# GLA heads: the attention's differences and factors two slots sooner, and the prompt's state product in the buffer of the rows of v

## The chip, the cores and the metric

One NeuronCore of a Trainium2 chip runs the whole kernel. The metric is the device time of one execution in microseconds (us), as the median of several runs. The time of one profiled execution is given beside it where it is used.

## The reference, cut to what matters

The kernel computes one inference step of a two-layer trunk for a prompt of 256 rows and 8 samples of 4 rows, 288 columns in all. Layer 0 has four GLA heads and four mLSTM heads, layer 1 is a Mamba-2 mixer. The change lies in the GLA heads of layer 0, in chunks of 64 rows:

```
gate = log_sigmoid(ag @ gla_w_a2 + gla_b_a) / 16
b = cumsum(gate, axis=1)                       # within a chunk
mid, b_last = b[:, c // 2], b[:, -1]
o_inter = (q * exp(b)) @ s
att = (q * exp(b - mid)) @ (k * exp(mid - b))^T   # masked
o = o_inter + att @ v
s_new = exp(b_last) * s + (k * exp(b_last - b))^T @ v
```

The **differences** below are the arguments of these exponentials (b - mid, b_last - b, and the ones between chunks). The **factors** are their exponentials multiplied by q or k. The **prompt's state product** is the last line for the prompt, which starts from a state of zeros; it is stored as the output `gla_p`.

## The kernel before

The large matmuls are projections: a weight tile of 256 columns is read in four units of 512 KB, and each unit is 24 matmuls of 128x288 on PE (fp32 split into a high and a low part, three products). A group of four units is a **slot**. A GLA head has six slots (q, k, two of v, two of the gate z), an mLSTM head eight. What I call unit (i, j) is unit j of slot i of the head at hand.

Four engines work on a unit in turn, each with a ring of four buffers. SP loads `w_raw` once `w_lo` of four units before is made. ACT copies it to `w_hi` (L126) once PE is done with the unit four places before. DVE forms `w_lo` (L132). PE multiplies (L145 to L147) and waits for `w_lo`. So while PE runs unit (i, j), ACT and DVE prepare unit (i+1, j), and PE has at most four finished units ahead of it.

The work of a head runs in two turns. In its own turn (q0 of that head) the projections are made and evacuated by ACT into `proj` (L968), and DVE and ACT prepare the attention in between the units: `v_gla_differences` (DVE, into `factors`, the tile DD), the exponentials `a_e0` (ACT, L974 and L975), `v_gla_factors` (DVE), `v_stacks` (DVE, sums for the samples). In the next turn, beside the next head's projections, the attention itself runs after slots 0 to 3 (`t_att`, `t_krows`, `t_pv`, `t_rms` on PE, with `a_part` and `v_part`), and the 16 updates of the samples' states run in slots 4 and 5: PE multiplies two of them after each unit (L888) into four rotating banks, and DVE adds them into `state` (L1276) after the `w_lo` of that unit. The order of each engine is that of the program. Semaphores carry the waits.

In the loops of DVE and ACT the calls stand at fixed units: the differences behind unit (4, 1), the exponentials behind (4, 3), the factors behind (5, 1), the stacks behind (5, 2). In slot 3 ACT copies the prompt's state product from two banks into `pst`, which lies in the first 1,024 columns of `factors`, and POOL stores it from there. DVE therefore waits for that store (`pstate_stored`) ahead of the differences.

The differences read `gb` (in `head_rows`), the sums of the gates of one head. These sums are formed by DVE at the very start, in `Gates0.vector`, in the turn of head 0: four scans (L560) behind unit (2, 0) and four behind (2, 1). POOL then stores all of them to a buffer in HBM (`Gates0.gpsimd`, L470), waits until that store has landed, and loads the two tiles of head 0 back (`load_gates`, L715). After that it waits for `g0.done`, which DVE sets behind unit (2, 2), and loads the samples' states (L710). In the later heads `load_gates` is issued at the start of the head's turn, behind the state loads.

Of the kernel before, what the change touches and what calls it, by code (L numbers as in the profile page):

```python
# [34 lines left out]
T = TP + TS  # L35
S0 = TP
KT = D // P
HD = 4
DK, DV = 256, 512
# [534 lines left out]
def ab_mixers(nc, core, io, out, scr, g, ws):  # L574

    with ExitStack() as tmp:
        sb = lambda n, s, d=F32: core.sb(n, s, d, tmp)
        sem = lambda n: nc.alloc_semaphore(name="ab_" + n)
        act_b, DD, mlb = sb("proj", [P, 12, T]), sb("factors", [P, 2, G_N]), sb("head_rows", [P, R_N])
        ks4, vs4, att = sb("k_stack", [P, 2, P]), sb("v_stack", [P, 4, P]), sb("att", [P, 416])  # L580
        vrow, krow = sb("v_rows", [P, 2, DV]), sb("k_rows", [P, 2, DK])
# [19 lines left out]
        sq, tz, cy, cth = wide[:, 0, :, 0:T], wide[:, 1, :, 0:T], wide[:, 0], wide[:, 1]  # L601
        var, r, t1 = (sb(n, [P, T]) for n in ("var", "r", "t1"))
        rden = t1
        pst = DD[:].rearrange("p k c -> p (k c)")[:, 0:2 * DV].rearrange("p (k v) -> p k v", k=2)
        dec = sb("decay", [P, 2, NB])
        wn, cw, ncur, acur = sb("norm_w", [P, 4]), sb("conv_w", [P, 4, 5]), sb("n_cur", [P, 2, NB]), sb("a_cur", [P, 3])
        tail = sb("conv_tail", [P, 4, 27])
# [378 lines left out]
        def a_part(act, slot, ml, h, H, st):  # L986
            if slot == 0:

                act.wait_ge(s["proj_free"], (h * 8 + (24 + 8 + 2)) if ml else (h * 6 + (6 + 2)))
                act.wait_ge(s["v_turned"], H + 1)  # L990
                for j in range(2):
                    act.activation(vrow[:, j], B[5 + j][:, :], ACT.Copy)
                act.activation(v3[:], B[7][0:96, :], ACT.Copy)
                act.activation(vs[96:128], B[7][96:128, :], ACT.Copy).then_inc(s["v_rows"], 1)
                if ml:
                    act.wait_ge(s["o_ready"], H)
                    act.activation(sq, act_b[:, 4:8], ACT.Tanh, scale=0.5).then_inc(s["tanh_o"], 1)
                if not (isinstance(H, int) and H == 0):
                    act.wait_ge(s["o_ready"], H)
                act.activation(tz, act_b[:, 8:12], ACT.Tanh, scale=0.5).then_inc(s["tanh_z"], 1)  # L1000
            if slot == 1:
                if ml:
                    act.wait_ge(s["den"], h + 1)
                    act.activation(rden[:], B[4][:, 0:T], ACT.Abs).then_inc(s["den_read"], 1)
                act.wait_ge(s["states"], H + 1)
                act.activation(state_rows(ml), B[7][:, :], ACT.Copy).then_inc(s["state_rows"], 1)
            if slot == 2:
                if not ml:
                    for f in range(4):
                        act.wait_ge(s["o_psum"], H * 4 + (f + 1))  # L1010
                        if f == 0 and not (isinstance(H, int) and H == 0):
                            act.wait_ge(s["o_stored"], H * 16)
                        act.activation(oT[:, f], B[4 + f][:, 0:T], ACT.Copy).then_inc(s["o_out"], 1)
                    act.wait_ge(s["o_out"], H * 4 + 4)
                else:
                    act.wait_ge(s["k_rest"], h + 1)
                act.activation(sq, oT[:], ACT.Square).then_inc(s["o_sq"], 1)
            if slot == 3:
                act.wait_ge(s["pstate"], H + 1)
                if not (isinstance(H, int) and H == 0):  # L1020
                    act.wait_ge(s["pstate_stored"], H * 16)
                act.activation(pst[:, 0], B[4][:, :], ACT.Copy)
                act.activation(pst[:, 1], B[5][:, :], ACT.Copy).then_inc(s["pstate_out"], 1)
                act.wait_ge(s["var_ok"], H + 1)
                rsqrt_act(act, r[:], var[:], st).then_inc(s["r_first"], 1)
# [14 lines left out]
        @block.scalar  # L1040
        def _(act):
            st = Steps(act, s["act"])
            act.sem_inc(s["proj_free"], 2)
            for ml, h, q0, sml, sh, H in turns(act):
                st.restart()
                if ml is None:
                    a_out(act, sh, H, st)
                    continue
                slots = 8 if ml or sml else 6
                for i in range(slots):  # L1050
                    for j in range(UNITS):
                        if ml is not None:
                            split_hi_unit(act, core, ws, q0 + i + 1, j)
                        if sml is None:
                            g0.scalar(act, (i, j), st)
                        if ml == 0 and (i, j) == (4, 3):
                            a_e0(act, "gla", h, st)
                        if ml and (i, j) == (5, 0):
                            a_e0(act, "conv", h, st)
                        if ml and (i, j) == (5, 2):  # L1060
                            a_e0(act, "exps", h, st)
                    if ml is not None:
                        a_evac(act, ml, h, q0, i)
                    if sml is not None and i < (8 if sml else 6):
                        a_part(act, i, sml, sh, H, st)
                if ml == 0:
                    act.wait_ge(s["upd_done"], h * UPD + 4)
                    act.activation(dec[:], samples2(gb[:, :, S0:T])[:, :, :, TD - 1], ACT.Exp, scale=1.0 / 16
                                   ).then_inc(s["gb_used"], 1)


        def v_gla_differences(dve, h):

            dve.wait_ge(s["gb_in"], h * 16 + 16)
            if not (isinstance(h, int) and h == 0):
                dve.wait_ge(s["pstate_stored"], h * 16)
            for kt in range(2):
                c4 = lambda ap: ap.rearrange("p (c t) -> p c t", t=CH)
                sub = lambda o, a_, b_: dve.tensor_tensor(o, a_, b_, ALU.subtract)
                gk, D1 = gb[:, kt], DD[:, kt]  # L1080
                sub(c4(D1[:, 0:TP]), c4(gk[:, 0:TP]), c4(gk[:, 0:TP])[:, :, CH // 2:CH // 2 + 1].broadcast_to([P, 4, CH]))
                gs1 = samples(gk[:, S0:T])
                sub(samples(D1[:, S0:T]), gs1, gs1[:, :, TD // 2:TD // 2 + 1].broadcast_to([P, NB, TD]))
                sub(c4(D1[:, G_QR:G_QR + 192]), c4(gk[:, CH:TP]), c4(gk[:, 0:192])[:, :, CH - 1:CH].broadcast_to([P, 3, CH]))
                dve.tensor_copy(D1[:, G_QE:G_QE + TS], gk[:, S0:T])
                o = G_KI
                for c in range(1, 4):
                    sub(D1[:, o:o + CH * c], gk[:, CH * c - 1:CH * c].broadcast_to([P, CH * c]), gk[:, 0:CH * c])
                    o += CH * c
                sub(D1[:, G_KF:G_KF + TP], gk[:, TP - 1:TP].broadcast_to([P, TP]), gk[:, 0:TP])  # L1090
                ins = sub(samples(D1[:, G_KF + TP:G_N]), gs1[:, :, TD - 1:TD].broadcast_to([P, NB, TD]), gs1)
            ins.then_inc(s["gates_taken"], 1)

        def v_gla_factors(dve, h, st):

            dve.wait_ge(s["proj_free"], h * 6 + (4 + 2))
            dve.wait_ge(s["e_exp"], h + 1)
            q, k = act_b[:, 0:2], act_b[:, 2:4]
            prod = lambda c0, n, x: dve.tensor_tensor(DD[:, :, c0:c0 + n], DD[:, :, c0:c0 + n], x, ALU.mult)
# [9 lines left out]
                o += CH * c  # L1109
            st.then_wait(dve.tensor_tensor(kf[:], DD[:, :, G_KF:G_N], k, ALU.mult))  # L1110

        def v_stacks(dve, ml, h, H, st):

            for stack, x, order in ((ks4, kf[:, :, S0:T], (0, 0, 1)), (vs4, act_b[:, (0 if ml else 4):(4 if ml else 8), S0:T], (0, 1, 0))):
                r4 = stack[:].bitcast(F32R)
                for i, o in enumerate(order):
                    if o == 0:
                        dve.tensor_copy(r4[:, :, TS * i:TS * i + TS], x)
                st.then_wait(dve.tensor_copy(stack[:, :, 96:128], x))
                i = order.index(1)  # L1120
                st.then_wait(dve.tensor_tensor(r4[:, :, TS * i:TS * i + TS], x, stack[:, :, 0:TS], ALU.subtract))
# [46 lines left out]
        def v_ml_silu(dve, h, st):  # L1168

            dve.wait_ge(s["e_tanh"], h + 1)  # L1170
            dve.wait_ge(s["pstate_stored"], h * 16 + 64)
            st.then_wait(dve.tensor_scalar(cy[:, 2:4, 0:CL], cy[:, 2:4, 0:CL], DK ** -0.5, None, ALU.mult))
            for m in range(4):
                o = DD[:, m % 2, (m // 2) * T:(m // 2) * T + T]
# [123 lines left out]
        def _(dve):  # L1298
# [4 lines left out]
            for ml, h, q0, sml, sh, H in turns(dve):  # L1303
# [6 lines left out]
                for i in range(8 if ml or sml else 6):  # L1310
                    for j in range(UNITS):
# [6 lines left out]
                            u0 = ((i - 4) * UNITS + j) * n  # L1318
                            v_update(dve, H, u0, u0 + n)

                        if ml == 0 and (i, j) == (4, 1):
                            v_gla_differences(dve, h)
                        if ml == 0 and (i, j) == (5, 1):
                            v_gla_factors(dve, h, st)
                        if ml == 0 and (i, j) == (5, 2):
                            v_stacks(dve, ml, h, h, st)
                        if ml and i == 4:
                            if j == 0:
                                v_ml_start(dve, h, st)
# [7 lines left out]
                        if ml and (i, j) == (6, 2):  # L1337
                            v_ml_mask(dve, h, st)
                        if ml and (i, j) == (6, 3):
                            v_stacks(dve, ml, h, h + 4, st)  # L1340
                    if sml is not None and i < 4:
                        if i == 0 and sml:
                            v_tail(dve, sh)
# [1165 lines left out]
```

## Time and profile before

| | us |
|---|---|
| median of 3 runs (2172.79 to 2173.29) | 2173.1 |
| the profiled execution, its own time | 2173.59 |
| its span from the first to the last instruction | 2172.1 |
| PE busy | 2059.9 |
| DVE busy | 1451.2 |
| ACT busy | 1003.4 |
| POOL busy | 281.6 |

An engine's busy time is the sum of its instructions over the span. PE's matmuls overlap and their ends are modelled, so a busy PE can hide short gaps; the distance between the starts of two matmuls tells more. A wait is the idle time before an instruction, with what ended it. The granted clock of PE is printed as a share of 2.4 GHz: 1.00 is 2.4 GHz and 0.50 is 1.2 GHz.

### The profile page before, as it was taken

The numbers are of one execution on the slowest core, as the hardware profiler recorded it, in microseconds if no ns is written. First come the engines' busy times: TensorE is split into PE (matmuls) and PEld (weight loads), VectorE is DVE, ScalarE is ACT, GpSimd is POOL, SyncE is SP. The second block draws the span as 40 slices with busy tenths as digits, with TensorE's granted clock in tenths as the row PEclk, the third lists the DMA queues.
The fourth block names the chain that finished last, engine by engine and source line by source line (L and its number), as shares of the span: only waits on it lengthen the run. The fifth ranks groups of instructions, "written<-read, shape, count | busy, mean of one in ns | idle before, by whom it ended". The sixth has DMA issues, their size and how long they took to land. (4 is left out here: it accounts for less than half of the span.)

```text
span 2172.1 us, 40716 instructions
## 1 busy us (share of the span) xinstructions
PE 2059.9 (95%) x14985; PEld 1928.6 (89%) x14985; DVE 1451.2 (67%) x2682; ACT 1003.4 (46%) x1516; POOL 281.6 (13%) x425
## 2 busy tenths in 40 slices
PE   5899999999999999999999799999999999989996
PEld 3898989998989999998999799888889888879996
DVE  7553747566658485676655567878888788785544
ACT  3444444443433444353334336556456565564432
POOL 1010202010101111020100011131221211210000
PEclk9899999999999999999999799999999999999998
DMA  5584849485847668495975466576675766766851
GB/s 147 140 274 123 279 145 305 153 289 156 284 127 233 214 190 267 146 330 169 325 227 167 115 200 185 168 213 187 202 207 168 218 186 183 216 203 194 289 172 63
DMA packets 337133, 437.59 MB, mean 201 GB/s; under 512 B 17624, under 2 KB 296664, under 8 KB 335532
## 3 DMA queue, kind: packets, MB, share of 16 engines
q1 hardware_dynamic: 298316, 297.67, 45.4%
q0 software_dynamic: 38448, 137.76, 18.8%
q8 instruction: 112, 1.84, 0.4%
q14 instruction: 33, 0.27, 0.0%
q10 hardware_dynamic: 224, 0.05, 0.0%
HBM read 355.35 MB, written 80.06 MB: 200 GB/s over the span
## 5 line engine op out<-in xcount | busy, mean ns | idle before, releaser
L145 PE MATMUL bank<-xn_hi,w_hi 128*128 128x288 f32 x3584 | 1080.7, 302 | 19.8 <-issue 9.4
L146 PE MATMUL bank<-xn_lo,w_hi 128*128 128x288 f32 x3584 | 1062.1, 296 | 0.0
L147 PE MATMUL bank<-xn_hi,w_lo 128*128 128x288 f32 x3584 | 1059.4, 296 | 0.0
L132 DVE TENSOR_TENSOR w_lo<-w_raw,w_hi 128x1024 fp32r<-128x1024 f32 x512 | 624.3, 1224 | 590.0 <-ACT w_hi L126 580.4
L126 ACT ACTIVATE w_hi<-w_raw 128x1024 fp32r<-128x1024 f32 x512 | 541.0, 1059 | 926.5 <-PE bank L147 820.8
L145 PEld LDWEIGHTS bank<-xn_hi,w_hi 128*128 128x128 f32 x3584 | 677.5, 189 | 46.4 <-issue 26.4
L146 PEld LDWEIGHTS bank<-xn_lo,w_hi 128*128 128x128 f32 x3584 | 678.4, 189 | 6.0
L147 PEld LDWEIGHTS bank<-xn_hi,w_lo 128*128 128x128 f32 x3584 | 679.2, 190 | 0.0
L1276 DVE SCALAR_TENSOR_TENSOR state<-state,decay,bank 128x512 f32<-128x512 f32 x128 | 92.2, 741 | 0.0
L1906 POOL DMA_DIRECT2D out_ssm_s<-ssd_state x64 | 48.2, 759 | 303.6 <-DVE ssd_state L2337 241.5
L2174 ACT ACTIVATE ssd_state<-ssd_state,ssd_we 128x128 f32<-128x128 f32 x256 | 82.6, 415 | 0.0
L147 PE MATMUL bank<-oc_o_hi,w_lo 128*128 128x288 f32 x256 | 76.3, 298 | 0.0
L145 PE MATMUL bank<-oa_o_hi,w_hi 128*128 128x288 f32 x256 | 75.8, 296 | 0.0
L145 PE MATMUL bank<-oc_o_hi,w_hi 128*128 128x288 f32 x256 | 75.6, 295 | 0.0
L146 PE MATMUL bank<-oc_o_lo,w_hi 128*128 128x288 f32 x256 | 75.6, 295 | 0.0
L146 PE MATMUL bank<-oa_o_lo,w_hi 128*128 128x288 f32 x256 | 75.5, 295 | 0.0
L147 PE MATMUL bank<-oa_o_hi,w_lo 128*128 128x288 f32 x256 | 75.3, 294 | 0.0
L2276 DVE SCALAR_TENSOR_TENSOR ssd_conv_out<-ssd_conv_in,ssd_conv_w,ssd_conv_out 128x312 f32<-128x312 f32 x144 | 67.4, 537 | 0.0
L2322 DVE TENSOR_SCALAR ssd_decay<-ssd_neg_c,ssd_cols_cur 128x128 f32<-128x128 f32 (+1 forms) x256 | 58.7, 271 | 1.9
L1900 POOL DMA_DIRECT2D ssd_state<-in_state_ssm x64 | 47.7, 752 | 82.7 <-DMA out_ssm_s<-ssd_state 76.5
L888 PE MATMUL bank<-v,k3m 96*128 96x512 f32 x128 | 49.7, 414 | 5.4 <-DVE state L1276 5.1
L146 PEld LDWEIGHTS bank<-oc_o_lo,w_hi 128*128 128x128 f32 x256 | 48.3, 189 | 0.0
(457 smaller groups left out, 2291.4 us busy)
## 6 DMA issues: line engine op xcount, KB each, us to landing
w_raw<-in_w_in_ab SPq DMA_DIRECT2D x224, 512.0 KB, 4.0
w_raw<-in_w_in_c SPq DMA_DIRECT2D x128, 512.0 KB, 4.1
w_raw<-in_w_out_ab SPq DMA_DIRECT2D x64, 512.0 KB, 4.3
w_raw<-in_w_out_c SPq DMA_DIRECT2D x64, 512.0 KB, 3.5
state<-in_state_gla POOLq DMA_DIRECT2D x32, 512.0 KB, 10.1
out_gla_s<-state POOLq DMA_DIRECT2D x32, 512.0 KB, 4.4
state<-in_state_mlstm_c POOLq DMA_DIRECT2D x32, 512.0 KB, 11.1
out_mc_s<-state POOLq DMA_DIRECT2D x32, 512.0 KB, 4.9
```

The costliest lines, as they stand in the source:

```text
L126: act.activation(core.w_hi[:, j], core.w_raw[:, j % RAW], ACT.Copy).then_inc(ws["hi"], 1)
L132: dve.tensor_tensor(core.w_lo[:, j], core.w_raw[:, j % RAW], core.w_hi[:, j].bitcast(F32), ALU.subtract).then_inc(ws["split"], 1)
L145: pe.matmul(banks[m][:, 0:T], core.w_hi[:, j, kk, col], hi[:, k], start=f, stop=False)
L146: pe.matmul(banks[m][:, 0:T], core.w_hi[:, j, kk, col], lo[:, k], start=False, stop=False)
L147: ins = pe.matmul(banks[m][:, 0:T], core.w_lo[:, j, kk, col], hi[:, k], start=False, stop=e)
L888: pe.matmul(B[4 + i % 4][:, :], k3m[:, b, kt * P:(kt + 1) * P], v3[:], start=True, stop=True).then_inc(s["upd"], 1)
L1276: dve.scalar_tensor_tensor(state[:, b, kt], state[:, b, kt], dec[:, kt, b:b + 1], B[4 + i % 4][:, :], ALU.mult, ALU.add).then_inc(s["upd_d ...
L1900: pool.dma_start(state[:, b], ssm_in[b, bass.ds(gg * 512, 512), :].rearrange("(q p) n -> p q n", p=P)).then_inc(st_in[half], 16)
L1906: pool.dma_start(ssm_out[b, bass.ds(gg * 512, 512), :].rearrange("(q p) n -> p q n", p=P), state[:, b]).then_inc(st_out[half], 16)
L2174: ins = act.activation(state[:, b, q], state[:, b, q], ACT.Copy, scale=we[:, q, e:e + 1])
L2276: ins = dve.scalar_tensor_tensor(cy[:, m, 0:CL], xp[:, m, tap:tap + CL], w_, cy[:, m, 0:CL], ALU.mult, ALU.add)
L2322: ins = dve.tensor_scalar(PP[rows, h, c0:c1], nb[rows, h, i0:i0 + c1 - c0], cc[rows, col, h:h + 1], 0.0, ALU.add, ALU.min)
```

## The change

Five things are done.

- In the GLA heads DVE's differences move from behind unit (4, 1) to behind (2, 1), ACT's exponentials from (4, 3) to (2, 3), DVE's factors from (5, 1) to (3, 1). The factors wait for the evacuation of slot 1 instead of slot 3.
- `v_stacks` takes a slice of its two jobs: the one of k moves from (5, 2) to (3, 2), the one of v to (4, 2), behind a wait for the evacuation of slot 3. In the mLSTM heads both stay at (6, 3).
- `pst` is now `vrow`, the tile that holds the rows of v.
- ACT's wait for the store of the product moves from the copies in slot 3 to the writing of `vrow` in slot 0.
- DVE's waits for that store, ahead of the differences and in `v_ml_silu`, become waits for the scores of the head before (`att`).

```
-        pst = DD[:].rearrange("p k c -> p (k c)")[:, 0:2 * DV].rearrange("p (k v) -> p k v", k=2)
+        pst = vrow
...
                 act.wait_ge(s["v_turned"], H + 1)
+                if not (isinstance(H, int) and H == 0):
+                    act.wait_ge(s["pstate_stored"], H * 16)
                 for j in range(2):
                     act.activation(vrow[:, j], B[5 + j][:, :], ACT.Copy)
...
                 act.wait_ge(s["pstate"], H + 1)
-                if not (isinstance(H, int) and H == 0):
-                    act.wait_ge(s["pstate_stored"], H * 16)
                 act.activation(pst[:, 0], B[4][:, :], ACT.Copy)
...
-                        if ml == 0 and (i, j) == (4, 3):
+                        if ml == 0 and (i, j) == (2, 3):
                             a_e0(act, "gla", h, st)
...
             dve.wait_ge(s["gb_in"], h * 16 + 16)
             if not (isinstance(h, int) and h == 0):
-                dve.wait_ge(s["pstate_stored"], h * 16)
+                dve.wait_ge(s["att"], h)
...
-            dve.wait_ge(s["proj_free"], h * 6 + (4 + 2))
+            dve.wait_ge(s["proj_free"], h * 6 + (2 + 2))
             dve.wait_ge(s["e_exp"], h + 1)
...
-        def v_stacks(dve, ml, h, H, st):
-
-            for stack, x, order in ((ks4, kf[:, :, S0:T], (0, 0, 1)), (vs4, act_b[:, (0 if ml else 4):(4 if ml else 8), S0:T], (0, 1, 0))):
+        def v_stacks(dve, ml, which, st):
+
+            jobs = ((ks4, kf[:, :, S0:T], (0, 0, 1)), (vs4, act_b[:, (0 if ml else 4):(4 if ml else 8), S0:T], (0, 1, 0)))
+            for stack, x, order in jobs[which]:
...
             dve.wait_ge(s["e_tanh"], h + 1)
-            dve.wait_ge(s["pstate_stored"], h * 16 + 64)
+            dve.wait_ge(s["att"], h + 4)
...
-                        if ml == 0 and (i, j) == (4, 1):
+                        if ml == 0 and (i, j) == (2, 1):
                             v_gla_differences(dve, h)
-                        if ml == 0 and (i, j) == (5, 1):
+                        if ml == 0 and (i, j) == (3, 1):
                             v_gla_factors(dve, h, st)
-                        if ml == 0 and (i, j) == (5, 2):
-                            v_stacks(dve, ml, h, h, st)
+                        if ml == 0 and (i, j) == (3, 2):
+                            v_stacks(dve, ml, slice(0, 1), st)
+                        if ml == 0 and (i, j) == (4, 2):
+                            dve.wait_ge(s["proj_free"], h * 6 + (4 + 2))
+                            v_stacks(dve, ml, slice(1, 2), st)
...
-                            v_stacks(dve, ml, h, h + 4, st)
+                            v_stacks(dve, ml, slice(0, 2), st)
```

How the instructions stand now is shown at two places. The first is DVE in the turn of head 0, behind units (2, 0) and (2, 1). `g_abs_u` holds the sums of the gates, `head_rows` the two tiles of head 0 that were loaded back, `factors` takes the differences, and the four small copies are what DVE does behind unit (2, 2), at the end of which it sets `g0.done`. Rows with - stand there before, rows with + after, the others in both.

```order
 L132 TENSOR_TENSOR w_lo<-w_raw,w_hi 128x1024
 L560 SCALAR_TENSOR_TENSOR g_abs_u<-keep,g_min_u 128x288 x4
-L132 TENSOR_TENSOR w_lo<-w_raw,w_hi 128x1024
-L563 COPY ml_history<-bank 128x384
-L564 COPY ml_nT<-bank 128x64
-L565 COPY ml_a_cols<-bank 128x12
-L566 COPY ml_decay_cols<-bank 8x4
-L132 TENSOR_TENSOR w_lo<-w_raw,w_hi 128x1024 x7
 L1079 TENSOR_TENSOR factors<-head_rows 128x256
 L1079 TENSOR_TENSOR factors<-head_rows 128x32
```

Eight splits of weights and the four copies stood between the last scan and the first difference; now none does.

The second place is DVE in slot 4 of the later heads (one loop body serves heads 1 to 3). Before, the end of the differences and what follows them, at unit (4, 2):

```order
L1079 TENSOR_TENSOR factors<-head_rows 128x192
L1079 TENSOR_TENSOR factors<-head_rows 128x256
L1079 TENSOR_TENSOR factors<-head_rows 128x32
L131 REGISTER_ALU
L132 TENSOR_TENSOR w_lo<-w_raw,w_hi 128x1024
L1275 REGISTER_ALU
L1276 SCALAR_TENSOR_TENSOR state<-state,decay,bank 128x512
```

After, the same unit (the line of the update is L1277 now):

```order
L1277 SCALAR_TENSOR_TENSOR state<-state,decay,bank 128x512
L131 REGISTER_ALU
L132 TENSOR_TENSOR w_lo<-w_raw,w_hi 128x1024
L1276 REGISTER_ALU
L1277 SCALAR_TENSOR_TENSOR state<-state,decay,bank 128x512
L1276 REGISTER_ALU
L1277 SCALAR_TENSOR_TENSOR state<-state,decay,bank 128x512
L1329 REGISTER_ALU
L1119 CAST v_stack<-proj 128x4x32 x2
```

The updates of unit (4, 2) now follow those of (4, 1) with one split between them, and the stack of v comes behind them.

## Rows read from the trace of the kernel before

**Rows 1.** The page's part 1: engine, busy us, share of span, instructions.

```profile
PE 2059.9 (95%) x14985; PEld 1928.6 (89%) x14985; DVE 1451.2 (67%) x2682; ACT 1003.4 (46%) x1516; POOL 281.6 (13%) x425
```

**Rows 2.** Stretches, PE, head 0: stretch, us, busy (instructions), granted clock, DMA share, GB/s.

```profile
93.12:157.31 64.19, 64.19 (x483) 1.00 0.81 261
```

**Rows 3.** Timeline, PE, head 2, slots 4 and 5: start, us, line, tiles, [idle before].

```profile
324.94 0.44 PE L888 MATMUL bank<-v,k3m 96*128 96x512 f32 x1
...
329.06 0.64 PE L888 MATMUL bank<-v,k3m 96*128 96x512 f32 x2
...
333.45 0.49 PE L888 MATMUL bank<-v,k3m 96*128 96x512 f32 x1 [0.56 <-DVE state L1276]
...
337.64 0.64 PE L888 MATMUL bank<-v,k3m 96*128 96x512 f32 x2
...
341.31 0.64 PE L888 MATMUL bank<-v,k3m 96*128 96x512 f32 x2
```

**Rows 4.** Waits of PE in 316 to 360 us (head 2): total, times, longest.

```profile
PE bank L888 <- DVE state L1276: 0.9, 3, 0.6
```

**Rows 5.** Timeline, DVE, head 2, around unit (4, 2).

```profile
326.54 1.40 DVE L1276 SCALAR_TENSOR_TENSOR state<-state,decay,bank 128x512 f32<-128x512 f32 x2
...
332.66 1.40 DVE L1276 SCALAR_TENSOR_TENSOR state<-state,decay,bank 128x512 f32<-128x512 f32 x2
```

**Rows 6.** Stretches, DVE, head 2: differences; factors; stack of k.

```profile
327.85:331.52 3.67, 3.67 (x19) 1.00 1.07 399
341.39:345.21 3.82, 3.70 (x9) 1.00 1.07 403
...
347.60:348.34 0.74, 0.69 (x5) 1.00 0.75 105
```

**Rows 7.** Timeline, DVE, head 0, behind unit (2, 1).

```profile
103.24 2.70 DVE L560 TENSOR_TENSOR_SCAN g_abs_u<-keep,g_min_u 128x288 f32<-128x288 f32 x4
105.85 1.21 DVE L132 TENSOR_TENSOR w_lo<-w_raw,w_hi 128x1024 fp32r<-128x1024 f32 x1
```

**Rows 8.** Timeline, POOL: issues of the store and loads of gates.

```profile
106.23 0.58 POOL L470 DMA_DIRECT2D scr_gcum<-g_abs_u  x1 [20.59 <-DVE g_abs_u L560]
111.99 0.55 POOL L715 DMA_DIRECT2D head_rows<-scr_gcum  x1 [5.17 <-DMA scr_gcum<-g_abs_u]
...
258.78 0.57 POOL L715 DMA_DIRECT2D head_rows<-scr_gcum  x1
```

**Rows 9.** DMA issues, KB, us to landing: store; loads of heads 0, 1, 2.

```profile
scr_gcum<-g_abs_u POOLq DMA_DIRECT2D x1, 1152.0 KB, 5.5
head_rows<-scr_gcum POOLq DMA_DIRECT2D x1, 288.0 KB, 6.1
...
head_rows<-scr_gcum POOLq DMA_DIRECT2D x1, 288.0 KB, 3.0
...
head_rows<-scr_gcum POOLq DMA_DIRECT2D x1, 288.0 KB, 13.9
```

**Rows 10.** Stretches, PE: two after idle times, then one idle time.

```profile
1917.58:1921.23 3.65, 3.65 (x16) 0.52 0.50 197
69.39:74.56 5.17, 5.17 (x23) 0.51 0.26 89
45.52:49.02 3.50, 0.00 (x0) 1.00 0.00 0
```

**Rows 11.** Timeline, PE: the first matmul after an idle time in layer 1.

```profile
1917.58 0.58 PE L145 MATMUL bank<-xn_hi,w_hi 128*128 128x288 f32 x1 [9.40 <-issue]
```

**Rows 12.** Timelines of head 2, slots 2 and 3: ACT, DVE, PE.

```profile
297.42 0.71 ACT L968 ACTIVATE proj<-bank 128x288 f32<-128x288 f32 x2 [4.49 <-PE bank L857]
...
308.19 1.23 DVE L132 TENSOR_TENSOR w_lo<-w_raw,w_hi 128x1024 fp32r<-128x1024 f32 x1 [1.98 <-ACT w_hi L126]
...
313.31 0.46 DVE L1252 TENSOR_TENSOR wide<-wide 128x288 f32<-128x288 f32 x1
...
313.82 0.75 PE L877 MATMUL bank<-wide,ones 128*128 128x288 f32 x2
```

**Rows 13.** Stretch, ACT, head 2: the two exponentials.

```profile
331.64:334.54 2.90, 2.87 (x3) 1.00 0.42 123
```

## The prediction

> **What bounds the kernel now.** I read the busy times first: PE works 95% of the span [rows 1], so time comes or goes only where PE's matmuls stand apart. Then I looked at the turns that the change touches, PE first, to see whether it waits there and for whom.
>
> In the turn of head 0 PE does not wait. The stretch from the first unit of slot 2 to the end of head 1's slot 0 holds 20 units in 64.19 us, at 2.4 GHz throughout [rows 2]. So a unit takes 3.21 us, and every microsecond that is put in there shows in full.
>
> In the turns of heads 1 to 3 PE waits in slots 4 and 5, at the updates of the states. Undisturbed, a pair of update matmuls comes 3.67 us after the pair before (341.31 less 337.64). Between the pair of unit (4, 3) at 329.06 and that of (5, 1) at 337.64 lie 8.58 us where two such steps are 7.34: **1.24 us lost** [rows 3]. Between 324.94 and 329.06 lie 4.12, so 0.45 is lost there. PE's waits name DVE's update as the releaser, three of them in this turn [rows 4]; the turns of heads 1 and 3 read the same. The first loss has a plain cause: DVE ends the updates of unit (4, 1) at 327.94, forms the differences from 327.85 to 331.52, and only then makes the next split and the updates at 332.66, which PE needed at about 332.7 (329.06 + 3.67) and got at 333.45 and later [rows 3, 5, 6]. The earlier loss of 0.45 comes from the norm chain of slot 3, which the change does not shorten.
>
> **The change, part by part.** *Heads 1 to 3, what goes.* With the differences away from slot 4, the split of unit (4, 2) can follow the updates at once. It starts 3.67 us sooner, its updates end near 330.4 instead of 334.06, and PE asks for them at 332.7: no wait is left there. What DVE now has behind that unit, the stack of v, is under 1 us and has 2 us of room. That is 1.24 us for each of three heads: **-3.7 us**. In slot 5 the factors (3.82 us, rows 6) leave too, but PE's pairs there already stand 3.67 apart [rows 3], so that is worth nothing.
>
> *Heads 1 to 3, where it goes.* Slot 2: DVE and ACT have room. ACT idles 4.49 us before it evacuates slot 2, since it waits for PE's `t_pv` [rows 12], and the exponentials take 2.90 [rows 13]. The sums of the gates of head 2 are issued at 258.78 and land 13.9 us later, at 272.7 [rows 8, 9]; ACT's last copy of slot 2 ends at 297.42 less 4.49, and the differences come two units (6.4 us) before, at about 286.5. So that wait costs nothing. Slot 3: DVE idles about 2 us before each split (1.98 in rows 12). Factors and stack of k bring 3.82 and 0.69 [rows 6] between the second and the fourth split, and two gaps of 1.98, with about 0.2 from splits that run back to back, take up 4.1. So the sum of squares behind the fourth split comes about 0.4 late. PE's L877 starts at 313.82, just behind the end of that sum at 313.77 [rows 12]: PE loses 0.4 there. But the next thing PE waits for, the 0.45 at 324.94, hangs on ACT's and DVE's norm chain, which does not move; PE comes to it 0.4 later and waits 0.4 less. I book zero, with 0 to +1.2 for three heads in the range.
>
> *The buffer.* The product is written with the same two ACT copies, into a tile of the same size, and stored by the same DMA; the new waits (for `att`, and for the store in slot 0) are for things done a slot or more earlier. Zero on both sides: no instruction is added, and the old wait for the store ended nothing that the waits of PE name.
>
> *Head 0, what is added.* Here the differences now stand directly behind the last scan (the first rows of order), and they read what POOL stores and loads back in between. Before, eight splits of weights covered that round trip. Now DVE stands still for it, and behind DVE stand the splits that PE lives on. Step by step:
> - the last scan ends at 103.24 + 2.70 = 105.94 [rows 7]; POOL issues the store at 106.23, it lands after 5.5, and the load of head 0's gates is issued at 111.99 [rows 8, 9];
> - the load took 6.1 us for head 0, with the state loads issued right behind it, and 3.0 for head 1 [rows 9]. The state loads wait for `g0.done`, which now comes after the differences, and no weights are loaded while DVE stands still. So the lonely case is the nearer one: 3.0, landing at 115.0. Both ends stay for the range;
> - the differences take 3.67 [rows 6], to 118.7; the split that was next took 1.21 [rows 7], with a tenth for waking: 120.0.
>
> PE has two units of slot 3 ready when DVE stops. Slot 2 begins at 93.12, so unit (3, 2) is due after six units of 3.21: 112.4. **PE waits 120.0 - 112.4 = 7.6 us.** Nothing later takes this back, as PE has no idle time left in that turn.
>
> *Behind it.* ACT's exponentials are late as well (121.6), then the evacuation of slot 2 and two copies of weights (to 124.4), two splits (to 125.9), the factors (to 129.7) and the split of unit (4, 2), to about 131. PE needs units (4, 0) and (4, 2) at about 128.1 and 134.5, so none of it reaches PE. Weights held back and state loads now fall together: a load that took 13.9 us, as that of rows 9 did beside state loads, issued at 122 for unit (4, 3), would be split at 138.2 and is needed at 137.7. I take zero, and +0.5 for the range.
>
> *The clock.* After an idle time of 9.40 us PE ran at 1.2 GHz for 15 matmuls in 3.65 us, which at 133 ns each (a unit's 3.21 us through its 24) take 2.00 [rows 10, 11]: 1.65 us lost. In the other stretch at 1.2 GHz 22 matmuls took 5.17 instead of 2.93, so 2.24 lost; an idle time of 3.50 us left the granted clock at 1.00 [rows 10]. 7.6 us is nearer to 9.40 than to 3.50: **+1.65**, ends 0 and 2.24.
>
> *Sum.* 7.6 + 1.65 - 3.7 = **+5.5 us**. The profiled execution took 2173.59 (span 2172.1), so a like one would take 2179.1. The median before is 0.5 lower, which gives **2178.6**.
>
> For the round trip the Trainium skill has a price: "DMA: Bandwidth & Descriptors", in its section on the anatomy of one DMA from GpSimd, fits 2.0 us and the bytes at 436 GB/s. By it the store is 4.7 and the load 2.7 us (estimates from that page), where the rows have 5.5 and 3.0; the sum by it would be 1.1 us smaller, 2177.5.
>
> **The rivals.**
> - *The clock stays up, and the change is not measurably slower.* Place: PE's idle time in head 0's slot 3. If 7.6 us of idleness leave the clock at 2.4 GHz, as 3.50 did [rows 10], only 7.6 - 3.7 = +3.9 is left: 2177.0, within 0.2%. It decides from there: below 4.3 us no difference can be told. Against it speaks the 9.40 us of rows 11, after which it had fallen.
> - *A shorter round trip.* The store may have been slowed by weight loads, which now stop. It can hardly take less than the 3.0 us of a quarter of the bytes [rows 9]; half way, 4.3, gives 1.2 us less: 2177.4, on the border. The price of the Trainium skill's page "DMA: Bandwidth & Descriptors" stands with this case.
> - *A longer one.* The load takes 6.1 as it did for head 0 [rows 9], since the store's end and not the state loads held it: +3.1, 2181.7.
> - *PE does not feel it.* If more splits than I count were ready, or the differences waited for nothing, only the gain would stay: -3.7, 2169.4, which is still within 0.2%. With the 0.45 of each head gone as well it would be -5.1, 2168.0. Against it: the order of DVE leaves no split between scan and difference, and the semaphore of the load is the same as before.
>
> **How the numbers follow.** A measurement of this kernel can tell about 0.2%, 4.3 us, from no change: below 2168.8 is faster, above 2177.4 slower. The forecast has 0.50, the clock that stays up 0.12, the shorter trip 0.14 (half of it on each side of the border), the longer trip 0.16, no wait on PE 0.08 (0.03 of it faster). With most of the forecast's own spread above 2177.4 this makes slower 0.74, same 0.23, faster 0.03. The range leaves out the last rival and the far ends of the bounds: 7.6 - 1.2 and no clock loss, less 3.7, is +2.7, and 7.6 + 3.1 + 1.65 + 0.5 + 1.2 - 3.7 is +10.4. I give 2175.2 to 2183.2.
>
> **What the profile after would show.** Right: an idle time of 6 to 11 us on DVE before the first difference in head 0, ended by the load of gates; a wait of PE of about 7 us in that slot, the one before unit (3, 2), with the granted clock at 0.50 behind it; no wait at the pair behind unit (5, 0) of heads 1 to 3, whose turns are 1.2 us shorter. Wrong: PE's starts in head 0 as close as before; a load of gates that lands by 107; or turns of heads 1 to 3 that are not shorter, because slot 3's 0.4 or something else took the gain.

## The result and the profile after

The changed kernel takes 2176.1 us, the kernel before 2173.1 (medians of 17 runs each): a ratio of 1.0022, 95% interval 1.0014 to 1.003, so 3.0 to 6.5 us slower. (The ratio is not the quotient of the two medians, which differ by 3.1 us, near the low end of that interval.) The forecast was 2178.6 (2175.2 to 2183.2). A second set of runs of the changed kernel, on another occasion, gave 2177.6 and a ratio of 1.0032 (1.002 to 1.0043).

The profiled execution has its own time at 2178.8 us and a span of 2177.3, 5.2 more than before. PE's busy time has hardly moved against [rows 1]: what it gains in one place and loses in another cancels, so the sum doesn't tell where the difference stands, and stretches have to.

```profile
PE 2060.3 (95%) x14985; PEld 1932.1 (89%) x14985; DVE 1452.2 (67%) x2682; ACT 1003.6 (46%) x1516; POOL 281.6 (13%) x425
```

Stretches of PE in the turn of head 0 (start:end, us, busy with instructions, granted clock, DMA share, GB/s). The first three are the stretch up to the stop, the stop, and what runs behind it; the fourth is what the row of [rows 2] spans, slot 2 to the scores in head 1's slot 0:

```profile
93.18:112.43 19.25, 19.25 (x146) 1.00 0.61 199
112.43:119.78 7.35, 0.20 (x2) 0.71 0.14 40
119.78:125.71 5.93, 5.93 (x25) 0.50 0.75 226
...
93.18:167.40 74.22, 67.07 (x482) 0.93 0.72 230
```

64.19 us have become 74.22: 10.03 more. Six units run as before, then PE stands for 7.3 us, and the next 24 matmuls (the row's 25 count one at its edge) are granted 0.50, which is 1.2 GHz, and start 240 ns apart instead of 133. Undisturbed, 44.90 (64.19 less six units in 19.29) would follow the stop; 47.62 did, so **the clock took 2.7**.

Who is waited for is on three other engines. DVE's timeline, at the place of [rows 7] (start, us, line, tiles, idle before with its releaser):

```profile
114.83 0.80 DVE L1079 TENSOR_TENSOR factors<-head_rows 128x256 f32<-128x256 f32 x3 [8.84 <-DMA head_rows<-scr_gcum]
...
118.51 1.22 DVE L132 TENSOR_TENSOR w_lo<-w_raw,w_hi 128x1024 fp32r<-128x1024 f32 x1
```

POOL's timeline, the store and load of [rows 8], and the state loads:

```profile
106.29 0.58 POOL L470 DMA_DIRECT2D scr_gcum<-g_abs_u  x1 [20.61 <-DVE g_abs_u L560]
111.75 0.55 POOL L715 DMA_DIRECT2D head_rows<-scr_gcum  x1 [4.88 <-DMA scr_gcum<-g_abs_u]
121.15 5.78 POOL L710 DMA_DIRECT2D state<-in_state_gla  x8 [8.85 <-DVEq L567]
```

The DMA issues from 105 to 120 us, with KB and us to landing, as in [rows 9]:

```profile
scr_gcum<-g_abs_u POOLq DMA_DIRECT2D x1, 1152.0 KB, 5.2
...
head_rows<-scr_gcum POOLq DMA_DIRECT2D x1, 288.0 KB, 3.1
```

The chain reads in order of time: scan ends 106.00, store 106.29 and 5.2 us, load 111.75 and 3.1 us, differences from 114.83, split from 118.51, PE from 119.78. While PE stands, the DMA share is 0.14: 41 GB/s over 7.35 us is about the 288 KB of that load, so no weights to speak of arrive either.

For the round trip, the Trainium skill ("DMA: Bandwidth & Descriptors", section "Anatomy of one DMA — SWDGE (gpsimd) path") has a fit of 2.0 us and the bytes at 436 GB/s, which makes 4.7 and 2.7 us (estimates). This trace has 5.2 and 3.1, so the measured rows of before (5.5 and 3.0) were the nearer price, and the measurement decides.

In the turns of heads 1 to 3 the waits of [rows 4] are gone. Waits of PE in 90 to 560 us (total, times, longest); before, the line of L888 read 5.1 us in 14 waits, nine of them (2.6 us) in those turns, and that of L877 0.2 in one. The two waits at L888 that are left stand in the turn of head 4:

```profile
PE bank L145 <- DVE w_lo L132: 7.1, 1, 7.1
PE bank L877 <- DVE wide L1253: 2.1, 4, 0.6
PE bank L888 <- DVE state L1277: 2.0, 2, 1.9
```

The pairs of updates of head 2 in slots 4 and 5, which answer to [rows 3], now stand 3.67 apart throughout. PE's timeline:

```profile
323.20 0.75 PE L877 MATMUL bank<-wide,ones 128*128 128x288 f32 x2 [0.63 <-DVE wide L1253]
326.97 0.64 PE L888 MATMUL bank<-v,k3m 96*128 96x512 f32 x2
330.64 0.64 PE L888 MATMUL bank<-v,k3m 96*128 96x512 f32 x2
334.30 0.64 PE L888 MATMUL bank<-v,k3m 96*128 96x512 f32 x2
...
337.98 0.64 PE L888 MATMUL bank<-v,k3m 96*128 96x512 f32 x2
341.64 0.64 PE L888 MATMUL bank<-v,k3m 96*128 96x512 f32 x2
```

Turns, from the scores of one head to those of the next (PE, columns as above): that of head 1 after, then before. Those of heads 2 and 3 have the same lengths.

```profile
167.40:266.70 99.30, 98.67 (x721) 1.00 0.61 190
```

```profile
157.31:257.82 100.51, 99.50 (x721) 1.00 0.57 177
```

1.21 us shorter each, 3.6 for three. So the layer gains 3.6 and pays 10.0: **+6.4 us by the trace**. The span shows only 5.2. The rest is an accident of the two profiled executions: in layer 1, which the change does not touch, the same 52 instructions took 8.36 us before and 6.84 after, since PE was at 1.2 GHz for a moment there in the one and not in the other. That is 1.5 us; the 0.3 left the other way is not traced. The two stretches, before and then after (the granted clock is the last column but two):

```profile
1275.01:1283.37 8.36, 8.36 (x52) 0.80 0.46 131
```

```profile
1281.38:1288.22 6.84, 6.84 (x52) 1.00 0.53 156
```

### The profile page after: what moved, and what is told of

The parts are those of the page before. It is cut to its first block and busy times, and to the rows that moved or that the text cites. A ratio compares the mean times of both kernels' runs of the same rounds, so it can differ in the third digit from the quotient of the medians.

```text
span 2177.3 us, 40715 instructions
## 1 busy us (share of the span) xinstructions
PE 2060.3 (95%) x14985; PEld 1932.1 (89%) x14985; DVE 1452.2 (67%) x2682; ACT 1003.6 (46%) x1516; POOL 281.6 (13%) x425
## 5 line engine op out<-in xcount | busy, mean ns | idle before, releaser
L1277 DVE SCALAR_TENSOR_TENSOR state<-state,decay,bank 128x512 f32<-128x512 f32 x128 | 92.3, 742 | 0.0
L888 PE MATMUL bank<-v,k3m 96*128 96x512 f32 x128 | 47.5, 407 | 2.2 <-DVE state L1277 2.0
```

Of the source, the lines that this page charges most:

```text
L888: pe.matmul(B[4 + i % 4][:, :], k3m[:, b, kt * P:(kt + 1) * P], v3[:], start=True, stop=True).then_inc(s["upd"], 1)
L1277: dve.scalar_tensor_tensor(state[:, b, kt], state[:, b, kt], dec[:, kt, b:b + 1], B[4 + i % 4][:, :], ALU.mult, ALU.add).then_inc(s["upd_d ...
```

## The experiments

All edits are to the changed kernel. Each kernel is compared with the kernel before in the same set of runs, by their ratio and its 95% interval. What I call the **stretch** of head 0 runs from its slot 2 to the scores in the next turn, and the **turn** is that of the first of the later heads.

### The two halves apart

Heads 1 to 3 alone: in head 0 the differences, exponentials, factors and stacks go back to their old places. Head 0 alone has the condition the other way round.

```
-                        if ml == 0 and (i, j) == (2, 1):
+                        new = not (isinstance(h, int) and h == 0)
+                        if ml == 0 and (i, j) == ((2, 1) if new else (4, 1)):
                             v_gla_differences(dve, h)
```

and likewise (2,3) or (4,3), (3,1) or (5,1), (3,2) and (4,2) or (5,2).

> The changed kernel, with head 0 alone at its old places: differences behind (4, 1), exponentials behind (4, 3), factors behind (5, 1), stacks behind (5, 2). Theory 'two parts' (heads 1 to 3 gain 1.21 us each by the trace of the changed kernel, head 0 loses 7.35 us of waiting and up to 2.7 us of clock): 2173.1 - 3.6 = 2169.4, PE without a gap between the scans and head 1's slot 0, turns of heads 1 to 3 of 99.3 us. Rival 'the gain is larger and the loss smaller than the trace says': below 2168. Rival 'something else in the change costs, the buffer or the new waits': about 2173 or above.

> The other half: head 0 at the new places, heads 1 to 3 at the old ones (the product stays in the buffer of the rows of v). Theory 'two parts': turns of heads 1 to 3 of 100.5 us as before the change, head 0 longer by 7.35 us of waiting and the clock's part: 2173.1 + 7.4 = 2180.5 without the clock's part, 2183.1 with all of the 2.7 us that the profiled execution shows. This run and e1 together should move by as much as the change itself. Rival 'the loss is smaller than the trace says': below 2179.

Heads 1 to 3 alone: 2170.1, ratio 0.9989 (0.9978 to 1.0). The stretch is back at 64.19 and the turn keeps its gain:

```profile
93.81:158.00 64.19, 64.19 (x483) 1.00 0.83 268
158.00:257.27 99.27, 98.65 (x722) 1.00 0.61 191
```

Head 0 alone: 2181.0, ratio 1.0041 (1.0029 to 1.0054). The stretch takes 73.78, 9.59 more than before, and the turn 100.51 (163.51 to 264.02). PE's stop, and what follows up to the scores:

```profile
109.02:116.23 7.21, 0.16 (x2) 0.65 0.15 41
116.23:163.51 47.28, 47.28 (x336) 0.95 0.86 273
```

So the halves do not depend on each other: by the trace the one is worth -3.7 us, the other +9.6. Head 0 alone also keeps the product in the buffer of the rows of v, with turns as long as before, so that buffer and its new waits cost nothing in heads 1 to 3.

### Is it the round trip?

Without it: in head 0 the differences read the sums where DVE formed them, in `g_abs_u`, at the new place. ACT still waits for the load before its decay factors, which read the loaded copy.

```
-            dve.wait_ge(s["gb_in"], h * 16 + 16)
-            if not (isinstance(h, int) and h == 0):
+            first = isinstance(h, int) and h == 0
+            if first:
+                dve.wait_ge(g0.gc_d, 8)
+            else:
+                dve.wait_ge(s["gb_in"], h * 16 + 16)
...
-                gk, D1 = gb[:, kt], DD[:, kt]
+                gk, D1 = (g0.au if first else gb)[:, kt], DD[:, kt]
```

> The changed kernel, but head 0's differences read the sums of the gates where DVE formed them, in on-chip memory, and wait for the scans and not for the store and the load (ACT waits for the load ahead of the decay at the turn's end). All places are the new ones. Theory 'the wait is the round trip through HBM': DVE goes from the last scan to the differences at once, 3.67 us of work ahead of the next split, which the finished units cover; PE has no gap; 2169.4, as e1. Rival 'the differences at that place cost by themselves, with or without the wait': PE still waits some us ahead of unit (3, 2), 2173 to 2176.

2169.5, ratio 0.9986 (0.9974 to 0.9998). DVE goes straight from the scan to the differences, and PE does not stop. DVE's timeline, then PE's stretch:

```profile
103.10 2.70 DVE L560 TENSOR_TENSOR_SCAN g_abs_u<-keep,g_min_u 128x288 f32<-128x288 f32 x4
105.83 0.80 DVE L1083 TENSOR_TENSOR factors<-g_abs_u 128x256 f32<-128x256 f32 x3
...
109.51 1.22 DVE L132 TENSOR_TENSOR w_lo<-w_raw,w_hi 128x1024 fp32r<-128x1024 f32 x1
```

```profile
92.98:157.17 64.19, 64.19 (x482) 1.00 0.82 266
```

The 3.7 us of differences at this place cost nothing by themselves; the wait for the store and the load is all of it.

### How much cover does it need?

First with one split between the last scan and the differences of head 0, then with four, where all that belongs to them is one slot later than in the change.

```
-                        if ml == 0 and (i, j) == (2, 1):
+                        if ml == 0 and (i, j) == ((2, 2) if (isinstance(h, int) and h == 0) else (2, 1)):
                             v_gla_differences(dve, h)
```

The second has (3, 1) there, and (3, 3), (4, 1), (4, 2) for exponentials, factors and the stack of k in head 0.

> The changed kernel with the differences of head 0 one unit later, behind (2,2), so that one split of weights stands between the last scan and the wait for the round trip. Theory (PE stops because DVE, with its splits, stands still for a round trip of fixed length): each split that goes ahead gives PE one unit, 3.21 us: the wait before PE's next unit falls from 7.1-7.3 to 3.9-4.2 us, DVE's idle time before the first difference from 8.8 to about 7.5, and head 0's stretch from slot 2 to the scores of head 1 takes 68.2 us if the clock stays at 2.4 GHz after the shorter idle time, up to 69.5 if it falls. 2173.5 to 2175.0. Rival (the wait hangs on something else that the differences start, such as ACT's exponentials): still 7 us, 2176 to 2178.

> The changed kernel with head 0's differences, exponentials, factors and stack of k one slot later than in the change, at (3,1), (3,3), (4,1), (4,2): still one slot sooner than in the kernel before, with four splits of weights between the last scan and the differences. Theory: PE's due time moves by four units of 3.21, 12.8 us, more than the wait of 7.1-7.3 us: no wait is left, head 0's stretch takes 64.2 us, and the kernel stands with those that have the gain of heads 1 to 3 alone: 2168.5 to 2170.5. Rival (the state loads, now held back by the same place, make weights late): a wait of 0.5 to 1.5 us before a split in slot 4 or 5, 2170 to 2172.

With one split: 2175.9, ratio 1.0018 (1.0006 to 1.0031). PE runs seven units instead of six, then stops for 4.6 us where it stopped for 7.2 to 7.3. Both the wait and the stretch came out longer than I expected: DVE's wait ended later behind the scans (the load took 3.4 us here; the eight state loads were issued right behind it, at 108.80, since `g0.done` was already set), and the clock fell again, so that the stretch took 70.81 instead of 68.2 to 69.5. PE's stretches:

```profile
89.50:160.31 70.81, 66.40 (x482) 0.95 0.75 240
...
112.00:116.57 4.57, 0.16 (x3) 0.73 0.97 352
116.57:120.30 3.73, 3.73 (x15) 0.50 1.01 390
```

With four splits: 2169.1, ratio 0.9981 (0.9968 to 0.9995). DVE still waits 3.1 us for the load, and PE does not feel it:

```profile
DVE factors L1079 <- DMA head_rows<-scr_gcum: 3.1, 1, 3.1
```

```profile
89.68:153.86 64.18, 64.18 (x482) 1.00 0.81 262
```

### What does the clock cost?

PE is kept busy while it would wait: 54 matmuls behind unit (3, 1) of head 0, whose results nobody uses. They add work and take none away.

```
+                        if sml is None and (i, j) == (3, 1):
+                            for _ in range(54):
+                                pe.matmul(B[4][:, 0:T], core.xn_hi[:, 0, 0:P], core.xn_hi[:, 0], start=True, stop=True)
```

> The changed kernel with 54 matmuls more (about 7.2 us at 133 ns) that PE runs into an unused bank while it waits for unit (3, 2) in head 0; their result is not used. They fill the wait and lengthen nothing if the wait is as long as in the profiled execution. Theory 'the clock falls in that wait and costs about 2.7 us': granted clock 1.00 through head 0, and 1.4 to 2.7 us less than the changed kernel. Rival 'the clock's part is small in most executions': within 1 us of the changed kernel, with a granted clock of 1.00 in the profile all the same.

2178.5, ratio 1.0027 (1.0015 to 1.0038), which can't be told from the changed kernel's 1.0022: the 1.4 to 2.7 us that I expected to win did not show. The clock did stay at 1.00 for the whole stretch, yet this took 73.12, only 1.1 less than the 74.22. A new wait stands behind it, ahead of unit (5, 0), PE's timeline:

```profile
140.60 0.37 PE L145 MATMUL bank<-xn_hi,w_hi 128*128 128x288 f32 x1 [1.37 <-DVE w_lo L132]
```

DVE there waited 5.13 us for ACT's copy, and ACT 4.76 for `w_raw`. The loads of weights that had been held back run beside the eight state loads. If those are the cause, holding them until slot 4 is evacuated should remove the wait:

```
+            pool_wait(pool, s["proj_free"], 7)
             for b in range(NB):
                 load_state(pool, 0, 0, 0, b)
```

> The changed kernel with 54 more matmuls on PE behind unit (3,1) of head 0, as in the run that keeps PE busy (2178.5, head 0 from 92.98 or so to the scores of head 1 in 73.1 us, with a wait of 1.37 us for a split of weights), and POOL now holds the loads of head 0's states until slot 4 is evacuated. If that wait came from the state loads beside the held-back weights: it is gone, the stretch takes 64.2 + 7.2 = 71.4 to 71.8 us, and the time is 1.4 us lower than with the extra matmuls alone: 2176.5 to 2177.2. If the weights are late by themselves (four loads that were all held back): a wait of 1 us or more stays before a split, 72.5 to 73.2 us, no change of the time.

It did: 2177.0, ratio 1.0023 (1.0013 to 1.0033), no wait of PE for a split, and a stretch of 71.49, which is 64.19 and the 7.21 of the added matmuls, to 0.1:

```profile
90.26:161.75 71.49, 71.49 (x536) 1.00 0.73 232
...
109.55:116.76 7.21, 7.21 (x56) 1.00 0.15 41
```

DMA issues in either kernel: with states and weights together (119 to 143 us), then with states held (116 to 140):

```profile
w_raw<-in_w_in_ab SPq DMA_DIRECT2D x7, 512.0 KB, 9.8
```

```profile
w_raw<-in_w_in_ab SPq DMA_DIRECT2D x10, 512.0 KB, 4.3
```

So in the traces the clock costs 2.2 to 2.7 us (74.22 or 73.70 against 71.49), if the state loads are held as well. With the clock alone held up (73.12) only 0.6 to 1.1 come back, since the late weights take the rest. Holding the states in the changed kernel, without the added matmuls, was not run. The medians don't resolve any of this: the ratios overlap.

### Does it repeat?

The changed kernel once more.

> The changed kernel once more, on the chip of the runs beside it, to tell how far its time and the 1.2 GHz stretch behind the wait of head 0 repeat. Theory: wait of 7.1 to 7.4 us before unit (3,2), granted clock 0.50 behind it, stretch of head 0 in 73.5 to 74.5 us; 2176.1 to 2178.6. Rival (the clock falls only in some executions): no 1.2 GHz behind the wait in this one, 71.5 us.

2177.6, ratio 1.0032 (1.002 to 1.0043). The stop and the clock repeat: a stretch of 73.70 with 7.22 of stop, and 47.19 behind it where 44.90 would do, so 2.3 for the clock.

```profile
89.95:163.65 73.70, 66.64 (x483) 0.95 0.74 234
...
109.24:116.46 7.22, 0.17 (x2) 0.87 0.14 41
116.46:163.65 47.19, 47.19 (x337) 0.95 0.87 274
```

### What in the later heads is worth something?

From the kernel with heads 1 to 3 alone, first the stack of k is put off to (4, 2), beside that of v; then everything but the differences goes back to its old place.

```
-                        if ml == 0 and (i, j) == ((3, 2) if new else (5, 2)):
+                        if ml == 0 and (i, j) == ((4, 2) if new else (5, 2)):
                             v_stacks(dve, ml, slice(0, 1), st)
```

The second has (4, 3), (5, 1), (5, 2) and (5, 2) for exponentials, factors and the two stacks.

> Heads 1 to 3 as in the changed kernel, head 0 at the old places (as in the run that changes heads 1 to 3 alone, 2170.1), and in heads 1 to 3 the stack of k moved from unit (3,2) to (4,2), beside the stack of v. My theory (what slot 3 does later at the sum of squares is taken out of a wait that follows anyway): PE's wait at the sum of squares (L877) falls from 0.6 to 0.2 or less in each head, a wait of about 0.4 comes back at the updates (L888) in slot 4, and the turns stay at 99.3 us: 2169.5 to 2170.7. Rival (the 0.6 at L877 is a loss of its own): the turns get 0.4 to 0.6 us shorter, 2168.3 to 2168.9. Second rival (the stack is what slot 4 has no room for): waits at L888 above 0.6, turns above 99.7, 2171.3 or more.

> Of the change only DVE's differences of heads 1 to 3 stand at the new place; exponentials, factors and stacks of all heads, and the differences of head 0, are at the old places. My theory (the differences behind unit (4,1) cost 1.24 us a head, factors and stacks in slot 5 cost nothing): turns of 99.3 us as when all parts move (2170.1), no wait above 0.6 at the updates (L888), the one of 0.45 in slot 4 back, no wait of 0.6 at the sum of squares (L877). 2169.0 to 2170.8. Rival (the factors in slot 5 share in the loss): turns of 99.6 to 100.5 us, 2171 to 2173.

Stack of k later: 2167.8, ratio 0.9976 (0.9963 to 0.9989). That is below the 2169.5 to 2170.7 that I expected, and by the median alone the rival would have it (2168.3 to 2168.9), but the turn is the same to a hundredth, 99.27, and the waits of PE have changed places as my theory says. In the turn of head 2 PE starts L877 without a wait, and from 324.96 to 329.10 a pair of updates takes 4.14 instead of 3.67:

```profile
313.85 0.75 PE L877 MATMUL bank<-wide,ones 128*128 128x288 f32 x2
...
324.96 0.45 PE L888 MATMUL bank<-v,k3m 96*128 96x512 f32 x1
325.56 0.50 PE L888 MATMUL bank<-v,k3m 96*128 96x512 f32 x1 [0.15 <-DVE state L1277]
329.10 0.64 PE L888 MATMUL bank<-v,k3m 96*128 96x512 f32 x2
```

The traces also tell why the 0.6 at L877 costs nothing. Slot 4 hangs on ACT's `r` (L163 and L164), and ahead of it ACT loads a table for 1.28 us. With heads 1 to 3 alone the variance that L877 leads to is ready at 315.00, while that load ends at 315.55, so it can be half a microsecond late. ACT's and DVE's timelines of head 2 there, then DVE's with the stack of k later:

```profile
314.27 1.28 ACT L163 ACT_TABLE_LOAD   x1
314.54 0.46 DVE L1255 TENSOR_SCALAR var<-bank 128x288 f32<-128x288 f32 x1 [0.84 <-PE bank L877]
317.80 0.46 DVE L169 TENSOR_TENSOR t<-r 128x288 f32<-128x288 f32 x1 [1.53 <-ACT r L164]
```

```profile
318.38 0.46 DVE L169 TENSOR_TENSOR t<-r 128x288 f32<-128x288 f32 x1 [2.01 <-ACT r L164]
```

These turns begin at 257.27 and 257.85, so DVE gets `r` 60.53 us into the turn in both.

Differences alone: 2168.9, ratio 0.9984 (0.9972 to 0.9996), and the same turn again:

```profile
153.15:252.42 99.27, 98.97 (x721) 1.00 0.57 178
```

So the whole gain of the later heads comes from the differences, and the other moves neither help nor harm there.

### Trace against median, all kernels

The difference by the trace is what the stretch has over 64.19, and three times what the turn has over 100.51. Beside it stands the interval of the ratio times the median of before. Every one lies inside. The five that keep PE fed in head 0 lie below the changed kernel and below the kernel before, heads 1 to 3 alone only up to the edge of its interval.

| kernel | stretch | turn | by the trace | measured, us |
|---|---|---|---|---|
| changed | 74.22 | 99.30 | +6.4 | +3.0 to +6.5 |
| changed, again | 73.70 | 99.28 | +5.8 | +4.3 to +9.3 |
| head 0 alone | 73.78 | 100.51 | +9.6 | +6.3 to +11.7 |
| PE kept busy | 73.12 | 99.26 | +5.2 | +3.3 to +8.3 |
| the same, states held | 71.49 | 99.29 | +3.6 | +2.8 to +7.2 |
| one split between | 70.81 | 99.29 | +3.0 | +1.3 to +6.7 |
| heads 1 to 3 alone | 64.19 | 99.27 | -3.7 | -4.8 to 0.0 |
| no round trip | 64.19 | 99.30 | -3.6 | -5.6 to -0.4 |
| head 0 one slot later | 64.18 | 99.28 | -3.7 | -7.0 to -1.1 |
| differences alone | 64.19 | 99.27 | -3.7 | -6.1 to -0.9 |
| stack of k later | 64.19 | 99.27 | -3.7 | -8.0 to -2.4 |

## Why the prediction was right, point by point

- **Heads 1 to 3, -3.7.** Right: -3.6 in the trace, and the differences alone bring all of it. That the factors are worth nothing is shown by the kernel that moves the differences alone.
- **Slot 3's 0.4, booked at zero.** Right, and shown. The sum of squares came late and PE lost 0.63 at L877, half as much again as worked out, but the wait of 0.45 in slot 4 went away, and the turn was 99.27 whether the stack stood in slot 3 or not. ACT's chain to `r`, which that 0.45 hangs on, sets the pace either way.
- **The buffer, zero.** Right: head 0 alone has the new buffer and turns of 100.51, as before.
- **The wait in head 0, 7.6.** Right in place and cause (the kernel without the round trip has no wait), a little long: 7.3 in the trace (119.78 less 112.47, when PE's next unit was due), since the store took 5.2 instead of 5.5.
- **Behind it, zero.** It was zero in the changed kernel, but for a reason that I had not named: PE ran slowly there. The due times of 128.1 to 137.7 hold the clock's 1.65 without saying so. Once the clock was held up, the weights beside the state loads were late by 1.37 us, for unit (5, 0) and not (4, 3); holding the states back removed it. The end of +0.5 was too small for that case, and the rival in which the clock stays up, at 2177.0, left it out.
- **The clock, +1.65 with 2.24 as the far end.** This is the term that was mis-sized. It took 2.7, 2.3 and 2.4 us in the three profiles with the whole wait, and 2.05 even behind a stop of 4.6. I took the shorter of two stretches at 1.2 GHz in the rows; the longer one was the nearer price, the more so as its timeline has 21 starts and not the 22 that I counted, which makes 2.37 lost. The clock did not stay up in any profile with the stop. The row that spoke for it, 3.50 us of idleness at 1.00 [rows 10], was one execution's: behind that same stop at the start of head 0 the clock fell in the other eleven profiles (last section).
- **The sum, +5.5.** By the trace of the layer +6.4: the wait 0.3 less, the clock 1.1 more, the gain 0.1 less. The median came out at +3.1, and +5.6 in the second set. The interval of the first, 3.0 to 6.5, holds the forecast and just holds the +6.4; why its middle is lower than that of the second is not settled. The prediction set its border to "slower" at 2177.4: the first median, 2176.1, is still below it and the second, 2177.6, just above, so it was 17 runs and the interval that told the change from none.
- **The signs.** All that were named stand in the profile after: 8.84 us idle on DVE, ended by the load of gates; 7.1 us of waiting before unit (3, 2); a clock of 0.50 behind it; no wait at the pair behind (5, 0); turns 1.21 us shorter.
- **The chances and the range.** Two sums are off. The parts give at most 0.73 for slower (0.50, 0.07 and 0.16), not 0.74. The low bound worked out is 2175.8 (2173.1 + 2.7), and the range begins at 2175.2. Neither decides: 2176.1 lies above both.

The rival of a longer round trip is out (the load took 3.1; the 6.1 came back only with head 0 one slot later, where the state loads were issued right behind it), as is the one in which PE feels nothing. The shorter trip (2177.4) and the clock that stays up (2177.0) lie nearer to the first median than the forecast does, but of the one only 0.3 of its 1.2 us is in the trace, and of the other nothing. So the traces, and not the medians, tell them from the forecast.

## What to carry to other kernels

Before work is moved forward, look up what its inputs still have to do at the new place, and in the first pass of a loop above all: there the data came from a store and a load behind DVE's last scan, and eight splits had covered the round trip, which without them left DVE waiting for 8.8 us. Where the first pass differs, give it a place of its own (one slot later, with four splits between, kept the whole gain), or let it read the data where they were formed, which did as well. A stop of the engine that sets the pace cost more than its length here (2.05 to 2.7 us at the lower clock), and filling the stop with idle work shows what was hidden behind the slow stretch.

## What the runs showed of the hardware

The granted clock fell in each of the four profiles that had a stop of PE in slot 3 of head 0 (4.57 to 7.35 us), and the 18 to 24 matmuls behind it started 240 ns apart until it rose again. Elsewhere a fall did not repeat from one execution to the next. The stop of 3.50 to 3.60 us that ends near 49 us, ahead of everything the edits touch, stands in all twelve profiles: in that of the kernel before the clock stayed at 1.00 behind it, as [rows 10] have it, and in the other eleven it was at 0.50 within 2 us. So the length of a stop does not tell by itself whether the clock falls. PE's timeline and stretch with heads 1 to 3 alone:

```profile
49.21 0.58 PE L145 MATMUL bank<-xn_hi,w_hi 128*128 128x288 f32 x1 [3.50 <-ACTq L1043]
```

```profile
49.21:52.00 2.79, 2.79 (x12) 0.50 0.34 71
```

The same instructions of head 0 ahead of slot 2, which no edit touches, took 24.86 to 25.20 us in six of the twelve profiles, with the clock at 0.86 to 0.88, and 22.14 or 22.15 in the other six, with the clock at 1.00 (PE's stretches: before, repeated run):

```profile
68.14:93.12 24.98, 24.98 (x174) 0.87 0.42 94
```

```profile
67.80:89.95 22.15, 22.15 (x174) 1.00 0.52 89
```

2.8 us come or go there from one execution to another, nearly as much as the 3.1 between the two medians. The single runs say the same of the spread between the runs of one kernel: of the 17 of the changed kernel the shortest (2172.8) has the highest mean granted clock, 0.984, and the longest (2180.3) the lowest, 0.978, and over all 17 the time falls as the clock rises (correlation -0.94). Which stretches make up the rest of the spread is not shown. That is why stretches of a trace, cut at the same instructions, settled questions that the medians could not.
